# Griffin-style block on eight cores: the second head's keys go block by block of x, and the third head's eviction moves

## What was changed

In the loop over the blocks of x, TensorE now does both heads: the low-rank product, head 0's keys and, from block 1 on, head 1's keys of the same block (block 0 of head 1 stands directly ahead of block 1's). The squares' matmuls stand ahead of the last block. The load order becomes x0, first half of piece 0, x1, first half of piece 1, x2, x3, second half of piece 0, x4, second half of piece 1, x5, x6, x7, piece 2 and so on; now x7 is the tenth entry, which waits for the low part of piece 0. Piece 1 is split in halves, as piece 0 was. Piece 5 is split behind the low-rank part and no longer ahead of the logarithm. The copy of the low-rank product goes from ScalarE to VectorE. The eviction of head 2's keys goes from VectorE's part of `KT` 1 to its part of `Z` 2, directly behind the clamp into `t_b`.

```diff
-SPLIT_EARLY = 6
+SPLIT_EARLY = 5
...
-    return k if k < X_BEFORE else k + 1
+    return k if k == 0 else k + 1 if k == 1 else k + 2
...
-    return X_BEFORE if m == 0 else m + KB
+    return 2 * m + 1 if m < 2 else m + KB
...
+                if n == 3:
+                    sp.dma_start(raw_piece(n)[:, 0:HALF], wt[1][:, 0:HALF]).then_inc(w1_in, 16)
+                    weights_at = 2
+                    continue
+                if n == x_at(5):
+                    sp.dma_start(raw_piece(3)[:, HALF:], wt[1][:, HALF:]).then_inc(raw_in[raw_slot(3)], 16)
...
+                if k == 2:
+                    act.wait_ge(w1_in, 16)
+                    a.activation(w_hi[:, 1, 0:HALF], raw_piece(w_at(1))[:, 0:HALF], ACT.Copy).then_inc(w1_hi, 1)
+                if k == 5:
+                    wait_raw(act, w_at(1))
+                    a.activation(w_hi[:, 1, HALF:], raw_piece(w_at(1))[:, HALF:], ACT.Copy).then_inc(hi_done, 1)
...
-            high(1)
...
-            act.wait_ge(alow_pe, 1)
-            act.wait_ge(x_sq, KB)
-            a.activation(q_tok[:], pair(0), ACT.Copy).then_inc(low_out, 1)
...
+            act.wait_ge(alow_pe, 1)
             a.activation(rs_x[:, 0:P], t_b[:, 0:P], ACT.Exp, scale=-0.5).then_inc(rs_exp, 1)
...
+                if k == 2:
+                    dve.wait_ge(w1_hi, 1)
+                    v.tensor_tensor(w_lo[:, 1, 0:HALF], raw_piece(w_at(1))[:, 0:HALF],
+                                    w_hi[:, 1, 0:HALF].bitcast(F32), ALU.subtract).then_inc(w1_lo, 1)
+                if k == 5:
+                    dve.wait_ge(hi_done, 2)
+                    v.tensor_tensor(w_lo[:, 1, HALF:], raw_piece(w_at(1))[:, HALF:],
+                                    w_hi[:, 1, HALF:].bitcast(F32), ALU.subtract).then_inc(lo_done, 1)
...
-            low(1)
...
+            dve.wait_ge(alow_pe, 1)
+            v.tensor_copy(q_tok[:], pair(0)).then_inc(low_out, 1)
...
+                if h == 2:
+                    k_evict(2)
                 dve.wait_ge(z_ln, 2 * h + 2)
...
-                    if i in (1, 2):
-                        k_evict(i + 1)
+                    if i == 2:
+                        k_evict(3)
...
+            def second_head(k):
+
+                if k >= KB // 2:
+                    wait_lo(pe, 1)
+                pe.wait_ge(w1_hi, 1)
+                key_part(1, k, 0, 0)
+                key_part(1, k, 0, 1)
+                pe.wait_ge(w1_lo, 1)
+                return key_part(1, k, 1, 0, True)
+
             for k in range(KB):
+                if k == KB - 1:
+                    squares()
                 low_rank(k, 0)
...
+                if k == 1:
+                    second_head(0)
+                if k > 0:
+                    ins = second_head(k)
```

More of the change, by code:

```diff
@@ L118 @@
 GT_ROOM, GT_OFF = 512, 112
-SQUARES_BEFORE = 4
 def piece_size(m):
@@ L134, in after @@
     return KB + FIRST[step] + takes(step) + AHEAD
-X_BEFORE = 1
 HALVED = 2
 def x_at(k):
-    return k if k < X_BEFORE else k + 1
+    return k if k == 0 else k + 1 if k == 1 else k + 2
 def w_at(m):
-    return X_BEFORE if m == 0 else m + KB
+    return 2 * m + 1 if m < 2 else m + KB
 LIVES = {"raw": ("w_raw", 0, RAWS, 0, KB + PIECES),
@@ L349, in program @@
         cols_in, wga_in, wa2_in, const_in = sem("cols_in"), sem("wga_in"), sem("wa2_in"), sem("const_in")
+        w1_in, w1_hi, w1_lo = sem("w1_in"), sem("w1_hi"), sem("w1_lo")
         w0_in, w0_hi, w0_lo, x_hi_half, x_lo_half = (sem("w0_in"), sem("w0_hi"), sem("w0_lo"), sem("x_hi_half"),
@@ L1107, in k_block, with key_part @@
                              k == 0, k == KB - 1)
-            def key_part(h, k, w_part, x_part):
+            def key_part(h, k, w_part, x_part, stop=False):
                 w = weights(FIRST[("K", h)], k, P)[w_part]
@@ L1113, in key_part @@
                     ins = t_.matmul(ps[:, k_banks(h) + g, :], w, xg[x_part][:, k, g * HALF:(g + 1) * HALF],
-                                    start=k == 0 and w_part == 0 and x_part == 0, stop=k == KB - 1 and x_part == 1)
+                                    start=k == 0 and w_part == 0 and x_part == 0, stop=k == KB - 1 and stop)
                 return ins
+            def second_head(k):
[6 more added lines that the diff above has]
+                return key_part(1, k, 1, 0, True)
             for k in range(KB):
+                if k == KB - 1:
+                    squares()
                 low_rank(k, 0)
@@ L1130, in _ @@
                     low_rank(k, 1)
-                    ins = key_part(0, k, 0, 1)
-            ins.then_inc(piece_done, 1)
-            wait_lo(pe, 1)
-            for k in range(KB):
-                if k == SQUARES_BEFORE:
-                    squares()
-                for g in range(2):
-                    ins = k_block(1, g, k)
+                    ins = key_part(0, k, 0, 1, True)
+                if k == KB - 1:
+                    ins.then_inc(piece_done, 1)
+                if k == 1:
+                    second_head(0)
+                if k > 0:
+                    ins = second_head(k)
             ins.then_inc(piece_done, 1)
```

## What the kernel has to compute

```python
hn = rmsnorm(h, norm_mix)                          # rsqrt(mean(h*h) + 1e-6) per row
proj = hn @ w_in                                   # gq gk gv gg ga sq sk sv gate_a gate_b
log_alpha = log_sigmoid((ga @ w_alpha2) + b_alpha) / 16     # ga: 16 columns, "low rank"
cum = cumsum(log_alpha, within chunks of 64)
q_dec, k_dec = gq * 128**-0.5 * exp(cum), gk * exp(-cum)
k_to_end = gk * exp(total - cum)
o = (tril(q_dec @ k_dec.T)) @ gv + q_dec @ states  # 4 heads of 128 keys, 256 values
y_gla = (rmsnorm(o) * gla_norm * silu(gg)) @ w_branch_gla
y_swa = sliding_window_attention(sq, sk, sv) @ w_branch_swa   # 16 heads, 4 of keys
merged = sigmoid(gate_a) * y_gla + sigmoid(gate_b) * y_swa
h = h + merged @ w_out
h = h + relu(rmsnorm(h) @ w_up)**2 @ w_down
```

## Where the time went without the edit

| | us |
|---|---|
| median of 3 runs | 343.29 (342.49 to 343.33) |
| the profiled execution | 343.61 |
| its span, slowest core (core 0) | 341.8 |
| spans of the other cores | 339.8 to 341.2 |
| TensorE matmul busy | 335.1 (98%) |
| TensorE weight load busy | 273.5 (80%) |
| VectorE busy | 278.7 (82%) |
| ScalarE busy | 247.9 (73%) |
| read from memory | 82.4 MB, 243 GB/s over the span |

### Its profile

How to read it: one execution, slowest core, us unless ns; L and a number is a source line. 1 busy time by engine, 2 the same in 40 slices (tenths; PEclk the granted TensorE clock), 3 DMA queues, 4 the chain that set the end, 5 groups by cost and what they waited for, 6 DMA issues and landing times.

```text
span 341.8 us, 4440 instructions; the slowest of 8 cores (339.8 to 341.8 us)
## 1 busy us (share of the span) xinstructions
PE 335.1 (98%) x1624; PEld 273.5 (80%) x1624; DVE 278.7 (82%) x337; ACT 247.9 (73%) x336; POOL 1.0 (0%) x7
## 2 busy tenths in 40 slices
PE   8999999989999999999999999999999999999996
PEld 7786788868788888889887767787788788888885
DVE  3679979877987575568859976989999989998894
ACT  4979669937974464533969788877889788888880
POOL 0000000000000000000000000000000000000000
PEclk9999999999999999999999999999999999999999
DMA  6989523350999855769379999999999999999701
GB/s 167 340 244 300 166 85 125 123 157 22 286 302 244 275 191 151 189 197 304 146 210 286 328 307 332 335 328 333 305 337 336 336 335 309 312 342 332 258 2 61
DMA packets 23781, 83.21 MB, mean 243 GB/s; under 512 B 2768, under 2 KB 3152, under 8 KB 23760
## 3 DMA queue, kind: packets, MB, share of 16 engines
q1 hardware_dynamic: 22896, 81.47, 74.9%
q10 hardware_dynamic: 864, 1.46, 1.4%
HBM read 82.40 MB, written 0.52 MB: 243 GB/s over the span
## 4 chain that ended last, share of the span: by engine, by line
PE 76%; DVE 12%; ACT 5%; DMA 4%; issue 2%; SPq 0%; DVEq 0%; ACTq 0%
PE ps L1052 23%; PE ps L1054 22%; PE ps L1053 22%; DVE w_lo L767 3%; DMA w_raw<-xt 2%; DVE x_sqs L788 2%; DMA w_raw<-wt 2%; DVE t_e L850 2%; ACT w_hi L524 1%; DVE t_b L840 1%; PE ps L1331 1%; PE ps L1321 1%; PE ps L1354 1%; ACT t_a L588 1%; DVE xg_lo L808 1%
## 5 line engine op out<-in xcount | busy, mean ns | idle before, releaser
L524 ACT ACTIVATE w_hi<-w_raw 128x1024 fp32r<-128x1024 f32 (+1 forms) x63 | 64.8, 1044 | 17.4 <-PE ps L1054 14.8
L767 DVE TENSOR_TENSOR w_lo<-w_raw,w_hi 128x1024 fp32r<-128x1024 f32 (+1 forms) x63 | 73.3, 1206 | 4.5 <-ACT w_hi L524 4.5
L524 ACT ACTIVATE w_hi<-w_more 128x1024 fp32r<-128x1024 f32 x41 | 43.0, 1059 | 7.8 <-PE ps L1054 7.6
L767 DVE TENSOR_TENSOR w_lo<-w_more,w_hi 128x1024 fp32r<-128x1024 f32 x41 | 48.4, 1217 | 0.1
L767 DVE TENSOR_TENSOR w_lo<-w_gt,w_hi 128x1024 fp32r<-128x1024 f32 x32 | 37.9, 1217 | 2.3 <-ACT w_hi L524 2.3
L1052 PE MATMUL ps<-w_hi,xo_hi 128*128 128x512 f32 x96 | 38.5, 401 | 0.0
L524 ACT ACTIVATE w_hi<-w_gt 128x1024 fp32r<-128x1024 f32 x32 | 33.4, 1060 | 6.0 <-PE ps L1054 5.9
L1053 PE MATMUL ps<-w_lo,xo_hi 128*128 128x512 f32 x96 | 37.5, 390 | 0.0
L1054 PE MATMUL ps<-w_hi,xo_lo 128*128 128x512 f32 x96 | 37.4, 390 | 0.0
L1052 PE MATMUL ps<-w_hi,act_h_hi 128*128 128x512 f32 x64 | 25.9, 405 | 0.0
L1052 PE MATMUL ps<-w_hi,act_u_hi 128*128 128x512 f32 (+1 forms) x68 | 25.8, 380 | 0.0
(11 more groups left out here) (232 smaller groups left out, 705.7 us busy)
## 6 DMA issues: line engine op xcount, KB each, us to landing
w_raw<-wt SPq DMA_DIRECT2D x57, 512.0 KB, 6.5
w_more<-wt SPq DMA_DIRECT2D x41, 512.0 KB, 17.8
w_gt<-wt SPq DMA_DIRECT2D x32, 512.0 KB, 15.6
w_gates<-wt SPq DMA_DIRECT2D x9, 512.0 KB, 4.7
w_raw<-xt SPq DMA_DIRECT2D x6, 512.0 KB, 9.5
w_raw<-xh SPq DMA_DIRECT2D x6, 448.0 KB, 6.4
w_gates<-xh SPq DMA_DIRECT2D x2, 448.0 KB, 8.1
w_raw<-wt SPq DMA_DIRECT2D x2, 256.0 KB, 8.2
```

What stands on the lines that cost most here:

```text
L524: a.activation(w_hi[:, m % SLOTS, 0:size], raw_piece(n, size), ACT.Copy).then_inc(hi_done, 1)
L767: v.tensor_tensor(w_lo[:, s, 0:size], raw_piece(w_at(m), size), w_hi[:, s, 0:size].bitcast(F32), ALU.subtract).then_inc(lo_done, 1)
```

## Measured

About level: a run takes 0.49% less time than it did.

The changed kernel takes **341.06 us** (median of 9 runs, lowest 340.67), the kernel before 343.0 (median of 9, 342.21 to 343.41): a ratio of 0.9951, 95% interval 0.9931 to 0.9971. Forecast were 340.9, with a range of 340.0 to 342.4. In some executions, of the kernel before as of most others here, the cores of one die or of both run at a lower clock; those are left out of all comparisons (one of the nine above, 382.25 us), so some kernels keep few runs.

A forecast was written before the change was run, and what follows sets the result against it. The prediction took TensorE's matmuls, unchanged in number and shape, plus its gaps as the bound. Removing 0.82 + 1.56 = 2.38 us took core 0 from 341.8 to 339.4, hence 340.9 us forecast, range 340.0 to 342.4.

The forecast's parts named there:

- The wait at the third head: TensorE's 1.56 us gap before the third head's first half, ended by evicting its keys directly behind the clamp.
- ScalarE's last gate: Sign of being right: ScalarE's last gate starts near 74.2 instead of 76.58, keeping over 2 us of idle time ahead.
- The sum: Core 0's gains added, 0.82 + 1.56 = 2.38 us, taking its span from 341.8 to 339.4.
- The hole at the squares: TensorE's 0.82 us gap before the sum of squares on core 0, gone once the squares come later.
- only the third head's wait goes: Rival: the squares' hole brings nothing to the time, only 1.56 us are gained, 341.7 us; chance 0.18.
- The margin of the last x block: Last x block lands at 25.1 after 6.98 us of flight; VectorE's adds end at 34.0, 0.3 us ahead of need.
- The Trainium skill's fit: Flight of the last x block as 2.0 us plus bytes over 436 GB/s: 3.2 us, landing at 21.3; not used.
- the late case: Last x block lands at 25.1: low-rank copy ends at 40.0, with slack of 0.4 us, and 0.5 for its low part.
- What follows the squares: Logarithm at 36.4, copy on VectorE 1.2 us, low parts done at 42.0; nothing added, the stage shifts by 0.82 us.
- the stream of weights: Rival: from 180 to 220 us the busy weight transfers take the gain back, 343.3 us; chance 0.06.
- the scans: Rival: the moved eviction holds up VectorE's scans beyond their 2 us of cover, 1.5 us lost, 342.5 us; chance 0.04.
- the late block: Rival: the last x block's flight exceeds 7.3 us, each further microsecond delays the squares; up to 346.3 us; chance 0.10.

The follow-up runs named there:

- the part alone: Only the third head's first eviction moved directly behind its clamp, put into the kernel before: ratio 0.9953, 340.71 to 341.47 us in three runs.
- the first part: Second head among the x blocks with all that goes with it; alone, the changed kernel with the third head's eviction back behind the scans: ratio 1.002.
- the first series' run: An earlier single run of the kernel before with only the third head's eviction moved directly behind its clamp: 340.85 us.
- held-back load: Changed kernel with the last x block's load held on SP until the second head's weights are split too: 341.16 us (12 runs), ratio 0.9973.
- the second series: Repeat measurement; its six runs of the changed kernel with the third head's eviction back behind the scans: ratio 1.002, 342.64 to 344.08 us.

## Looking back

### Why the prediction was right, and where its steps were not

**The wait at the third head: right in size and mechanism.** 1.56 us were counted; the part alone gives 1.57 of mean span. VectorE waited 1.25 us for the keys (1.0 forecast), evicted from 64.05 to 65.28 (64.6 to 65.7), and the scans started at 65.20 (65.7). ScalarE's last gate began at 73.41 (74.2) with 3.29 us of idle time left in front, where over 2 were claimed. All of these are 0.4 to 0.8 us earlier than forecast, as the first gate already was (42.57 against 43.26). Most of that is the start of core 0: the twenty matmuls of the first two blocks of x took 6.22 us before (7.15 to 13.37) and 5.31 now, 0.91 less, and began 0.41 later. The sum had taken the part of the earlier trace rows's idle time that isn't at the squares as staying.

**The hole at the squares: right on core 0, and the step that failed in the sum.** The hole is gone, by the mechanism named. But the prediction took 0.82 us of one core in one execution as a gain of the kernel's time, "so the 0.82 us go on core 0" and from there into the sum of 2.38. Adding the first part to the third head's brought 0.25 us of mean span (338.73 to 338.48), and the average of the slowest cores did not move (339.40 and 339.43). With four executions of the one (338.71 with the first series' run) and thirteen of the other, and a scatter of 0.2 us between executions, even that quarter is only about twice its own standard error. In the trace of before only core 0 waits at the squares for more than 0.2 us. Over the 24 traced cores that have the squares in their old place, six have a hole there, 0.1 to 0.8 us, which is 0.11 us on average; that, and not 0.82, was to be had. The gain is the third head's 1.57 and about a quarter of a microsecond.

**Why the time came out near all the same.** Two errors of half a microsecond cancel. The sum started from 343.29, the median of three runs; 26 later runs of that kernel have a median of 342.8. And it took off 2.38 where 1.8 were to be had. 343.3 - 2.4 = 340.9, and 342.8 - 1.8 = 341.0. That the two met is luck. The rival "only the third head's wait goes" gave 341.7 by the same starting point; as a mechanism it is nearer to what the runs show than its chance of 0.18.

**The margin of the last x block.** Flight 5.6 us on core 0 where 6.98 was taken; landing by 23.46 (25.1 forecast), adds ended at 32.39 (34.0), margin 1.34 us (0.3), though other cores of this kernel came down to 0.3. The Trainium skill's fit (DMA: Bandwidth & Descriptors, "Anatomy of one DMA") had been worked out to an estimate of 3.2 us; this trace, with 5.6, does not agree with that either, so the row of the same place was the better guide, and a bit long. That each microsecond beyond the margin is one on TensorE holds at the squares (held-back load: 1.6 us late, 1.69 lost) and is too cheap behind them: the prediction gave the copy 0.4 us of slack in the late case and no price beyond it, and there the copy and ScalarE's exponential cost core 5 another 1.09 us.

**What follows the squares.** Copy on VectorE 1.23 us (1.2 forecast), product at 38.73, low parts done at 41.41 (42.0), so 1.16 us ahead of need against 1.2. The logarithm was at 35.65 (36.4). What the prediction did not see is the 2.50 us wait of ScalarE ahead of it for its own small load, which leaves 0.27 us of slack instead of an idle engine.

**Parts that do not add.** The prediction added the two parts as if independent. Together they do add, nearly; the first alone gives nothing in either series. In the execution where the trace shows why, VectorE's fuller queue turns a late last block of x into a longer wait at the third head, and that wait costs more than its length. In the changed kernel the same lateness is covered there: core 4's VectorE copied 4.45 us behind the squares instead of 3.74 and idled 0.67 us instead of 1.25 ahead of the eviction, and TensorE waited for neither. This interaction, and that the price of a wait is not one to one, was in none of its rivals. Of those the stream of weights fell (317 GB/s as before, no wait there) and so did the scans, held up by nothing; the late block is real as a mechanism and lay 1.3 us away on core 0, 0.3 on the closest core traced.

### What to carry to other kernels

Before a hole seen on the slowest core is counted as a gain, look for it on all cores: one that stands on every core (1.54 to 1.58 us on eight of eight) comes off the time in full, one that stands on one of eight is worth about its average over the cores and executions (0.11 us here, not 0.82). Test parts of a change apart and together, and compare the mean span of all cores beside the time of the slowest. And when an engine takes over work from another, ask whether it becomes a full queue up to the next place where it is waited for: what is late at the queue's head, here the last block of x, is then late there too, however early the other engines are.

### What the runs showed of the hardware

**A short wait of TensorE can cost about twice its length.** After a hole of 1.55 us at the root's columns the granted clock fell from 1.00 to 0.50 (2.4 to 1.2 GHz) on some cores, on core 0 from about 42.0 to 45.5 us, and by the mean clocks on 16 of 40 cores: 1.6 to 1.8 us lost beside the wait itself. With the first part alone, whose traced holes at the third head are 1.54 to 2.31 us, 5 of 88 cores have such a mean clock, all in the second series; the one with a trace had the hole of 2.31. In the kernel before, with 1.54 to 1.58 us, it is 1 of 208, without a trace. In the held-back run two cores waited 1.8 us ahead of their first low-rank matmul: on core 2 the clock reads 0.50 from 9 to 11 us, on core 5 it stays at 1.00. What sets these apart, with equal lengths, stays open; no run varied only that.

**The same loads land at different times on different cores.** The first low-rank matmul of the same kernel started between 6.46 and 7.56 us on the eight cores of one execution. Moving a small load ahead moved the wait to the next load behind it.

**Also open:** three runs of the changed kernel (341.91, 342.13 and 342.58 us) have one core at 340.1 to 340.8 us at full clock. Of these there is no trace, so whether it is a late last block, as in the held-back experiment, or a late start, can't be said.
